# Moving four small tensors from in front of the big buffers to behind them in SBUF

**Profile.** One profiled execution on the slowest core, in us unless ns is written; L12 is line 12 of the kernel. 1 busy time (PEld: TensorE's weight loads), 2 busy tenths in 40 slices (PEclk: granted clock), 3 DMA queues, 4 the chain that ended last, 5 costly groups with the idle time before them and its releaser, 6 DMA issues.

```text
span 3101.4 us, 41482 instructions
## 1 busy us (share of the span) xinstructions
PE 3000.0 (97%) x17696; PEld 2469.8 (80%) x17696; DVE 1741.0 (56%) x2154; ACT 1272.8 (41%) x1702; POOL 318.6 (10%) x285
## 2 busy tenths in 40 slices
PE   8988889999999999999999998999999999999999
PEld 5877678778888766778888775689998888878998
DVE  6444454547544775646544755676666453566665
ACT  5443333534322564434322545544444333344443
POOL 1010000110000100000000200124310000013240
PEclk9999999999999999999999999999999999999999
DMA  5331023223332311323332330133332222223331
GB/s 186 112 112 29 29 73 126 96 68 95 97 94 85 117 55 55 109 68 95 95 88 92 93 89 28 55 96 99 104 111 92 85 86 98 69 88 103 99 107 67
DMA packets 340104, 274.89 MB, mean 89 GB/s; under 512 B 28768, under 2 KB 308832, under 8 KB 339408
## 3 DMA queue, kind: packets, MB, share of 16 engines
q1 hardware_dynamic: 335552, 252.83, 26.5%
q0 software_dynamic: 4368, 19.41, 1.8%
HBM read 263.83 MB, written 8.39 MB: 88 GB/s over the span
## 4 chain that ended last, share of the span: by engine, by line
PE 87%; DVE 6%; ACT 5%; issue 2%; POOL 0%; DMA 0%; DVEq 0%; SPq 0%; ACTq 0%; POOLq 0%
PE ps L189 86%; ACT arena L203 2%; ACT whi L206 1%; DVE arena L220 1%; DVE arena L212 1%; DVE wlo L212 1%; PE ps L192 1%; DVE hT L212 1%; DVE xlo L220 0%; ACT L203 0%; DVE sml L229 0%; POOL arena L212 0%; ACT arena L206 0%; DVE split L212 0%; ACT split L206 0%
## 5 line engine op out<-in xcount | busy, mean ns | idle before, releaser
L189 PE MATMUL ps<-split,whi 128*128 128x512 f32 (+1 forms) x3008 | 889.6, 373 | 14.6 <-DVE hT L212 6.0
L212 DVE TENSOR_TENSOR wlo<-wraw,whi 128x2048 fp32r<-128x2048 f32 (+5 forms) x261 | 565.7, 2170 | 484.8 <-ACT whi L206 484.3
L189 PE MATMUL ps<-xhi,whi 128*128 128x512 f32 (+2 forms) x2040 | 764.7, 380 | 17.7 <-DVE xlo L212 7.2
L189 PE MATMUL ps<-xhi,wlo 128*128 128x512 f32 (+2 forms) x1984 | 741.8, 374 | 0.0
L189 PE MATMUL ps<-xlo,whi 128*128 128x512 f32 (+2 forms) x1944 | 729.9, 376 | 0.0
L189 PEld LDWEIGHTS ps<-split,whi 128*128 128x128 f32 x3008 | 549.4, 189 | 131.4 <-issue 25.0
L206 ACT ACTIVATE whi<-wraw 128x2048 fp32r<-128x2048 f32 (+5 forms) x261 | 456.9, 1754 | 337.3 <-PE ps L189 237.0
L189 PE MATMUL ps<-split,wlo 128*128 128x512 f32 (+1 forms) x1504 | 554.6, 369 | 0.0
L189 PEld LDWEIGHTS ps<-xhi,whi 128*128 128x128 f32 (+1 forms) x2040 | 381.7, 189 | 101.6 <-issue 14.6
L189 PEld LDWEIGHTS ps<-xhi,wlo 128*128 128x128 f32 (+1 forms) x1984 | 374.2, 189 | 69.0 <-issue 5.1
L189 PEld LDWEIGHTS ps<-xlo,whi 128*128 128x128 f32 (+1 forms) x1944 | 365.7, 188 | 67.9
(11 more groups left out here) (132 smaller groups left out, 2432.7 us busy)
## 6 DMA issues: line engine op xcount, KB each, us to landing
wraw<-in_ffn_w_up SPq DMA_DIRECT2D x128, 512.0 KB, 4.8
wraw<-in_odd_w_in SPq DMA_DIRECT2D x24, 1024.0 KB, 5.0
wraw<-in_ffn_w_gate SPq DMA_DIRECT2D x44, 512.0 KB, 3.7
wraw<-in_ffn_w_down SPq DMA_DIRECT2D x20, 1024.0 KB, 5.0
wraw<-in_ffn_w_down SPq DMA_DIRECT2D x24, 768.0 KB, 4.4
wraw<-in_xattn_wkv SPq DMA_DIRECT2D x16, 1024.0 KB, 5.5
wraw<-in_xattn_wq SPq DMA_DIRECT2D x8, 1024.0 KB, 5.0
wraw<-in_xattn_wo SPq DMA_DIRECT2D x8, 1024.0 KB, 5.0
```

What stands on the lines that cost most here:

```text
L189: return self.e.matmul(out, lhsT, rhs, start=start, stop=stop, skip_group_check=True)
L212: return self.e.tensor_tensor(out, a, b, op)
```

**Old kernel.**

| what | before |
|---|---|
| median of 3 runs | 3103.16 us (3100.77 to 3103.23) |
| the profiled execution's own time | 3103.16 us |
| its span in the trace | 3101.4 us |
| PE / PEld busy | 3000.0 us (97%) / 2469.8 us (80%) |
| DVE / ACT / POOL busy | 1741.0 us (56%) / 1272.8 us (41%) / 318.6 us (10%) |
| weight queue, share of 16 DMA engines | 26.5%, 252.83 MB |
| instructions | 41,482 |

**Computes.**

```python
def memory_cross_attention(xn, mem_n, wq, wkv, wo):
    q = (xn @ wq).reshape(B, T, XA_HEADS, XA_DH)
    kv = (mem_n @ wkv).reshape(B, M, 2, XA_HEADS, XA_DH)
    ...
    return o @ wo

def conv_glu_ffn(xn, w_up, conv_w, conv_b, w_down):
    u, gt = split_cols(xn @ w_up, (D_FF, D_FF))
    u = causal_dwconv(u, conv_w, conv_b)
    return (jax.nn.silu(u) * gt) @ w_down

def swiglu(h, w_gate, w_up, w_down):
    return (jax.nn.silu(h @ w_gate) * (h @ w_up)) @ w_down

def second_block(x, ...):
    for l in range(DEPTH):
        h = rmsnorm(x, norm_mix[l])
        mix = even_mixer(h, ...) if l % 2 == 0 else odd_mixer(h, ...)
        x = x + mix
        x = x + swiglu(rmsnorm(x, norm_ffn[l]), ...)
```

**Modification.** The declarations of ident (128 columns), ones (128), par (405) and sml (72) go from in front of hT to behind the weight buffers. They hold the identity matrix, a matrix of ones, the vectors of parameters and small scratch columns. With their padding they take 2,944 bytes of each partition; hT, xhi, xlo, wraw, whi and wlo so start 2,944 bytes lower (128 bytes past a multiple of 512), and the arena starts where it did. xf and xl are placed over xhi and xlo as before, since x0 is read after hT in both. No instruction is added, removed or put in another order.

```diff
@@ -412,10 +412,6 @@
         ps = Banks([ctx.enter_context(nc.psum_tensor(f"ps{i}", [P, 512], F32))[:, :] for i in range(8)])
         kvd = nc.dram_tensor("kv_scratch", (2, P, 4096), F32, kind="Internal").ap()
         kept = nc.dram_tensor("mem_scratch", (P, 4096), F32R, kind="Internal").ap()
-        ident = sb("ident", P)
-        ones = sb("ones", P)
-        par = sb("par", NVEC)
-        sml = sb("sml", 72)
         hT = sb("hT", 8 * T)
         x0 = nc.sbuf_base
         xhi, xlo = sbr("xhi", 8 * T), sbr("xlo", 8 * T)
@@ -426,6 +422,10 @@
         wlo = [sbr(f"wlo{i}", WSLOT) for i in range(NSPL)]
         W = Weights(raw_w, whi, wlo, [Sig(sem(f"weights_landed{i}")) for i in range(NRAW)],
                     Sig(sem("weights_hi")), Sig(sem("weights_lo")))
+        ident = sb("ident", P)
+        ones = sb("ones", P)
+        par = sb("par", NVEC)
+        sml = sb("sml", 72)
         a0 = nc.sbuf_base
         arena = sb("arena", ARENA)
```

**Forecast.** The prediction took TensorE to bound the kernel, its last-ending chain being 87% PE. Engines at 0 us and transfers at 0 to 2 us were summed as 3103.2 + 0 us, most likely 3103 us, range 3098 to 3109.

**Outcome.** Change in run time: +0.53%.

The kernel became slower: 3118.99 us as the median of five runs (3117.21 to 3120.8) against 3101.24 us before (3100.77 to 3103.23), a ratio of 1.0053 with a 95% interval of 1.0041 to 1.0065. That is 17.75 us, or 0.6%, clear of the interval and outside the range of the prediction.

The account below looks back on a forecast made before the run.

Parts of the forecast that it names:

- the term of 0 us for the engines: Engine instructions, including VectorE's tile operations and TensorE's matmuls from xhi, run no slower from the new addresses: 0 us.
- The transfers: Weight landings, 4.8 us at the median, come about 0.5 us later, hidden by three buffers except at first load: 0 to 2 us.
- The other side: Off-boundary writes slow landings or collide with engine reads, doubling the 11 us of wlo waits: about 3114 us; slower, chance 0.16.

**Why the prediction was wrong.**

The prediction said that the time could change only if an instruction or a transfer ran at another speed from another address. That frame held: no instruction was added or put in another order, and the same matmuls ran slower.

**The step that failed** is the term of 0 us for the engines. It looked at one instruction's own start address at a time, and for TensorE only at matmuls of the activations' part xhi with the weights' parts whi and wlo, which the change moves together. What counts is the distance between the two operands. The main cause of the loss is that the change put whi and wlo 128 bytes (modulo 256) off the arena: the 3,456 matmuls of 512 columns that move arena tiles (split in the traces) against them went from 227 to 233 ns from start to start. By the starts of the records, the steps of under 1 us grew by 13.3 us with whi and 6.1 us with wlo, 19.4 us in sum, and the medians differ by 17.75 us. The two profiled executions are 13.2 us apart: there all steps of under 1 us grew by 21.2 us, and longer ones, in which TensorE waits, shrank by 8.2 us. With the arena moved along, so that the large tensors kept the distances of before, the kernel took 3103.2 us; with the arena alone moved up by 128 bytes, and the small tensors left in place, 3119.32 us; with the weights and the arena moved up by 128 bytes, away from xhi and xlo, arena tiles were fast, xhi and xlo slow, and the kernel took 3124.68 us against 3102.44 us.

**The trace of before held the sign.** The prediction used one stage, from 1085 to 1200 us, in which tiles lie behind tiles of 515 columns, to show that VectorE does not care where a tile starts. It did not look at TensorE there. This is TensorE's timeline near the end of that stage, in the kernel before, and then the row of these 3 us in the windows view (PE, PEld, DVE, ACT, POOL busy us, granted clock, DMA share, GB/s):

```profile
1190.36 0.39 PE L189 MATMUL ps<-split,wlo 128*128 128x512 f32 x1
1190.59 0.63 PE L189 MATMUL ps<-split,whi 128*128 128x512 f32 x2
...
1192.45 0.39 PE L189 MATMUL ps<-split,wlo 128*128 128x512 f32 x1
```

```profile
1190.00:1193.00 3.00, 3.00 (x14) 2.12 (x12) 2.76 (x5) 0.93 (x2) 0.00 (x0) 1.00 0.53 155
```

Nine steps in 2.09 us are 232 ns each, at a granted clock of 1.00. Between 1085 and 1215 us, the steps of under 260 ns of all 512-column matmuls that move arena tiles against whi and wlo have a mean of 232 ns, those that move xhi or xlo 227 ns. Four tiles of 515 columns, at 4 bytes a column, push what lies behind them 48 bytes past a multiple of 256, and a second four push it to 96: the tiles of these rows start 48 to 96 bytes past the multiples of 256 on which the weights stood.

**VectorE** was read rightly, in that its time does not depend on where its tiles start: a 128x2048 wlo took 2290 ns before and after, though its tensors moved. The arena did not move in the change; with it alone 128 bytes up, its 128x512 tensor_tensor took 690 ns as the mean of all 175, against 691 ns before.

**The transfers** were read rightly, too, as to what they cost. The prediction let weights land a tenth later and held that the three weight buffers hide it. The median went from 4.8 to 5.0 us, and the waits of TensorE and its weight loads for wlo stayed at 11.2 us. The Trainium skill, "DMA: Bandwidth & Descriptors", section "How a descriptor splits into AXI transactions", says that a read transaction has to start at a 256-byte boundary, so that a descriptor which starts elsewhere fetches bytes it does not use. What moved here is the end written to, and no run counts transactions, so whether this lies behind the 0.2 us is not shown.

**The other side** that the prediction named was that late landings double TensorE's waits for wlo, which would give about 3114 us. Slower it was, but not by that: with landings at 5.1 us and the distances of the large tensors restored, the kernel took 3103.2 us. Its low chance for "slower", 0.16, rested on a search among single addresses.

**What stays open.** No run shows what inside the chip makes the distance count. A tile's own weights and those loaded beside it for the next matmul stood at the same residue in all slow groups, so the two were not told apart. Nor do the runs show why, at 64 bytes, the step into wlo is 2 ns longer than that into whi. Of distances modulo 256, 0, 64 and 128 were timed for the large groups, 64 with the arena above the weights only, and others between 48 and 96 only in the few matmuls of one stage. Why TensorE's longer waits differ between traces, 99 to 109 us in sum over the seven, is open, too; in the kernel before they are the longest.

**What to carry to other kernels.**

When a kernel is bound by 512-column matmuls that follow each other without gaps, as this one is, the SBUF layout is part of its tuning: put moving tiles and weights at the same residue of 256 bytes, and check it again after every small tensor that is declared ahead of them. A tensor of 32 unused columns cost this kernel 18 us. Other widths have to be timed for themselves: at a distance of 64 bytes the 256-column matmuls became faster. In the trace, compare start-to-start steps of matmul groups by the pair of tensors that they read; a group of the same shape at the same clock that steps slower than its neighbours is the sign.

**What the runs showed of the hardware that was not expected.**

At a mean granted clock of 0.990 to 0.992 (1.00 in the stretches shown), a float32r matmul of 128x512 stepped at 227 ns when the starts of its two operands differed by a multiple of 256 bytes, at 233 ns when they differed by 128 (alternating 229 and 238), and at 229 to 231 ns at 64. With 256 columns the order was another: 121 ns from start to start at a distance of 0, 120 to 121 ns at 128, and 116 ns at 64 (in the records, 284 to 286 ns, 282 to 286 ns and 278 to 280 ns as the mean of one). A load of whi or wlo for a moved arena tile took 188 to 190 ns in the records of all seven kernels.
